# Splitting the last weight tile of two output projections by token tile

## The chip, the cores and the metric

One Trainium2 chip, one of its NeuronCores. The metric is the device time of one execution in microseconds (us); lower is better. Engines are named as in the profile: PE (TensorE matmuls), PEld (its weight loads), DVE (VectorE), ACT (ScalarE), POOL (GpSimd), SP (SyncE, which here issues nearly all DMA transfers).

## The reference

256 tokens, model width 1024, two layers, all in float32. Each layer is a mixer (retention in the first, dilated attention in the second) followed by a routed mixture of 32 experts:

```
for layer in range(DEPTH):
    xn = rmsnorm(h, mixer_norm[layer])
    mix = retention(...) if layer == 0 else dilated_attention(...)
    h = h + mix                                    # mix ends in  y @ w_out
    hn = rmsnorm(h, ffn_norm[layer])
    h = h + hier_moe(hn, ...)                      # router, then 2 of 32 experts per token

grp_logits = xt @ w_grp + b_grp                    # 4 columns
exp_logits = xt @ w_exp + b_exp                    # 32 columns
hid = silu(xk @ w_gate[e]) * (xk @ w_up[e]);  hid @ w_down[e]
```

All 32 experts' weights are read: 3 x 2 MB each and layer.

## The kernel before, in words

The residual `h` lies in SBUF as two token tiles of 128 tokens (t = 0, 1) by 1024 columns. Semaphores order five instruction streams that are written out by hand, one per engine; an engine runs its stream in order.

**End of the mixer.** The output projection takes its weights in tiles of 2 MB: four in layer 1 (`project_out`, L823), two in layer 2 (`wo_step`). A tile holds 4 rows of 128 inputs. For each row r, token tile t and half nh of the output columns, `three_passes` issues three matmuls of 128x512 (lines L380 to L382: high and low parts of both operands). A tile is so 4 x 2 x 2 x 3 = 48 matmuls, in the order row, token tile, half. Each (t, nh) sums in a PSUM bank of its own. When a bank is complete DVE adds it to `h` (`add_out_dve`, L857) and counts `s_h` up. At its end the tile counts `s_used` up, which tells SP that the tile's buffer is free.

**Norm and router.** ACT sums the squares of token tile 0 (`ffn_norm_act`, L396), DVE those of tile 1 (L409). PE turns `h` (not yet normed) into `xT` by 16 transposes in four batches (`raw_transpose_pe`, L443): batches 0 and 1 are token tile 0, batches 2 and 3 tile 1. Batches 0, 1, 2 are copied from PSUM by ACT (L399), batch 3 by DVE (L413). `route_pe` multiplies `xT` by the router's weights (L1116; 16 matmuls, which the trace counts as 32), and DVE takes the logits out (L1168). From there a chain of small DVE steps picks group and experts. In parallel ACT takes a root (L401), DVE the reciprocal (L418), and ACT writes the normed `hn_by_k` (L404).

**Experts.** 8 groups of 4 experts. Per group PE gathers the tokens (L1323), then runs gate, up and down matmuls (L1375, L1414, L1433). The weights go through a ring of 10 slots of 2 MB. SP's list of loads is fixed: the first ten tiles (n = 0 to 9) are loaded while the mixer ends, each as soon as the memory under its slot is free; n = 8 and 9 wait for the end of the last projection tile. Load n = 10 waits until PE has used tile 0, the first quarter of the first group's gate weights (`gate_by_rows`, L1375), and so on.

Of the kernel before, what the change touches and what calls it, by code (L numbers as in the profile page):

```python
# [30 lines left out]
ACT = mybir.ActivationFunctionType  # L31
AX = mybir.AxisListType.X

P = 128
D = 1024
S = 256
TT = S // P
KD = D // P
# [125 lines left out]
def build(nc, x, ret_w_in, ret_w_out, kv_norm, w_kv, k_norm, dil_wq, q_norm, dil_wo, rel_bias,  # L164
# [4 lines left out]
    with ctx:  # L169
# [24 lines left out]
        h = place("h", H_AT, [P, TT, D])  # L194
        hn = place("hn", HN_AT, [P, TT, D])
        hn_by_k = place("hn_by_k", HN_AT, [P, TT, KD, P])
        xT = place("xT", WORK_AT, [P, KD, S])
        work = place("work", WORK_AT, [P, WORK])
# [17 lines left out]
        stat = sb("stat", [P, 3, 2 * RET_H])  # L216
# [63 lines left out]
        s_used = sem("ring_tiles_used")  # L280
# [55 lines left out]
        def row_halves(n, rows, r):  # L336

            def row(view, k, at):
                return view.rearrange("p (k c) -> p k c", k=k)[:, at, :]

            each = rows // 2
            return row(hi_piece(n, r // each), each, r % each), row(lo_tile(n), rows, r)
# [32 lines left out]
        def half_ready(pe, n, half):  # L375
            pe.wait_ge(s_lo, splits_done(n, half))

        def three_passes(out, left, right, first, last):

            nc.tensor.matmul(out, left[0], right[0], start=first, stop=False)  # L380
            nc.tensor.matmul(out, left[0], right[1], start=False, stop=False)  # L381
            return nc.tensor.matmul(out, left[1], right[0], start=False, stop=last)  # L382
# [7 lines left out]

        def ffn_norm_act(act, i):
            nc.scalar.activation(root_of_no_use[0:1, i:i + 1], ident[0:1, 0:1], ACT.Sqrt)
            act.wait_ge(s_h, H_DONE[i] - 2)
            nc.scalar.activation(hn[:, 0, :], h[:, 0, :], ACT.Square, accum_out=stat[:, 0, 0:1]).then_inc(s_sq, 1)  # L396
            for b in range(3):
                act.wait_ge(s_tp, 4 * i + b + 1)
                nc.scalar.copy(raw_T(b), raw_bank(b)).then_inc(s_xT_act, 1)  # L399
            act.wait_ge(s_var, i + 1)  # L400
            nc.scalar.activation(stat[:, 2, 0:TT], stat[:, 1, 0:TT], ACT.Sqrt).then_inc(s_std, 1)  # L401
            act.wait_ge(s_rstd, i // 2 + 1)
            for t in range(TT):
                nc.scalar.mul(hn_by_k[:, t, :, :], h[:, t, :].rearrange("p (c k) -> p k c", k=KD),  # L404
                              stat[:, 1, t:t + 1]).then_inc(s_hn, 1)

        def ffn_norm_dve(dve, i):
            dve.wait_ge(s_h, H_DONE[i])
            nc.vector.tensor_tensor_reduce(out=hn[:, 1, :], in0=h[:, 1, :], in1=h[:, 1, :], scale=1.0,  # L409
                                           scalar=0.0, op0=ALU.mult, op1=ALU.add,  # L410
                                           accum_out=stat[:, 0, 1:2]).then_inc(s_sq, 1)
            dve.wait_ge(s_tp, 4 * i + 4)
            nc.vector.tensor_copy(raw_T(3), raw_bank(3)).then_inc(s_xT_dve, 1)  # L413
            dve.wait_ge(s_sq, TT * (i + 1))
            nc.vector.tensor_scalar(stat[:, 1, 0:TT], stat[:, 0, 0:TT], 1.0 / D, EPS,
                                    ALU.mult, ALU.add).then_inc(s_var, 1)
            dve.wait_ge(s_std, i + 1)
            nc.vector.reciprocal(stat[:, 1, 0:TT], stat[:, 2, 0:TT]).then_inc(s_rstd, 1)  # L418
            dve.wait_ge(s_rstd, i // 2 + 1)
# [10 lines left out]
        def raw_bank(b):  # L430

            return bank[RAW_BANKS[b]].rearrange("p (k s) -> p k s", k=4)

        def raw_T(b):

            return xT[:, 4 * (b % 2):4 * (b % 2) + 4, b // 2 * P:(b // 2 + 1) * P]

        def raw_transpose_pe(pe, i):
            for b in range(4):
                if b % 2 == 0:  # L440
                    pe.wait_ge(s_h, H_DONE[i] - 2 + b)
                for k in range(4):
                    last = nc.tensor.transpose(bank[RAW_BANKS[b]][:, k * P:(k + 1) * P],  # L443
                                               h[:, b // 2, 4 * (b % 2) + k::KD], ident)
                last.then_inc(s_tp, 1)
# [131 lines left out]

        SPLIT_NORMS = (0, 2)  # L580
        tp_bank = (bank[0], bank[1], bank[6], bank[7])
        s_xT_act = sem("xT_batches_by_act")
        s_xT_dve = sem("xT_batches_by_dve")

        def batches_done(i, b, by_act):

            before = sum(((4, 3, 8, 3) if by_act else (4, 1, 8, 1))[:i])
            return before + (b + 1 if by_act or i in SPLIT_NORMS else 1)

        def transpose_pe(pe, i, overflow=None):  # L590
            if i == 0:
# [233 lines left out]
        def project_out(pe, first, tiles, rows, lhs, done, ready):  # L825


            kt = tiles * rows
            for j in range(tiles):
                for r in range(rows):  # L830
                    w = row_halves(first + j, rows, r)
                    k = j * rows + r
                    if k in ready:
                        pe.wait_ge(*ready[k])
                    if r % (rows // 2) == 0:
                        half_ready(pe, first + j, r // (rows // 2))
                    for t in range(TT):
                        for nh in range(2):
                            last = three_passes(bank[2 + 2 * t + nh],
                                                [v[:, k, t * P:(t + 1) * P] for v in lhs],  # L840
                                                [v[:, nh * 512:(nh + 1) * 512] for v in w],
                                                k == 0, k == kt - 1)
                            if k == kt - 1 and (t, nh) != (1, 1):
                                last.then_inc(done, 1)
                last.then_inc(s_used, 1)

        def add_out_dve(dve, first, tiles, done, banks=(2, 3, 4, 5)):

# [256 lines left out]
        def route_pe(pe, layer):  # L1105
            s = m[layer]
            i = 1 + 2 * layer
            pe.wait_ge(s_wg, layer + 1)
            turned = [bank[2][t * 64:t * 64 + MG + NE, 0:P] for t in range(TT)]
            for k in range(KD):  # L1110
                if k % 4 == 0:
                    pe.wait_ge(s_xT_act, batches_done(i, 2 if k == 0 else 1, True))
                if k == 4:
                    pe.wait_ge(s_xT_dve, batches_done(i, 3, False))
                for t in range(TT):
                    last = nc.tensor.matmul(turned[t], w_route[:, k, :], xT[:, k, t * P:(t + 1) * P],  # L1116
                                            start=(k == 0), stop=(k == KD - 1))
            last.then_inc(s["logits"], 1)
            pe.wait_ge(s["logits"], 2)
            for t in range(TT):  # L1120
                rows = slice(t * 64, t * 64 + MG + NE)
                last = nc.tensor.matmul(bank[3 + t][:, 0:MG + NE], logits_turned[rows, :], ident[rows, rows],
                                        start=True, stop=True)
            last.then_inc(s["logits"], 1)

            keep_warm(7)
            pe.wait_ge(s_chosen, layer + 1)
            A = rt[:, 0:64].rearrange("p (t e) -> p t e", t=TT)
            nc.tensor.matmul(bank[4][:, 0:64], tri, rt[:, 0:64], start=True, stop=False)
            nc.tensor.matmul(bank[4][:, 32:64], ones, A[:, 0, :], start=False, stop=True).then_inc(s["ranked"], 1)  # L1130

            nc.tensor.matmul(bank[5][:, 0:32], ones, A[:, 0, :], start=True,
                             stop=False).then_inc(s["over"]["used"], 1)
            nc.tensor.matmul(bank[5][:, 0:32], ones, A[:, 1, :], start=False, stop=True).then_inc(s["ranked"], 1)
            keep_warm(1)
# [616 lines left out]
        def dilated_pe(pe):  # L1752
# [204 lines left out]
            for pr in range(LATE, PAIRS):  # L1957
                values(pr)
                wo_step(2 * (pr - LATE) + 2)
                wo_step(2 * (pr - LATE) + 3)  # L1960
            for s in range(10, 32):
                wo_step(s)

        def dilated_act(act):
            act.wait_ge(s_tables, TABLES)
# [365 lines left out]
        @block.tensor  # L2331
        def _(pe):
            pe.wait_ge(s_one, 2)
            for _ in range(12):
                nc.tensor.matmul(bank[7][:, 0:P], rt[:, 0:P], rt[:, P:2 * P], start=True, stop=True)
            transpose_pe(pe, 0)
            retention_pe(pe)
            raw_transpose_pe(pe, 1)
            route_pe(pe, 0)
            overflow = moe_engine(pe, 0, group_pe)  # L2340
            transpose_pe(pe, 2, overflow)
            keep_warm(2, 5)
            dilated_pe(pe)
            raw_transpose_pe(pe, 3)
            route_pe(pe, 1)
            moe_engine(pe, 1, group_pe)

# [22 lines left out]
```

## Time and profile before

| | |
|---|---|
| time, median of 3 runs | 1398.99 us (1398.92 to 1400.33) |
| span of the profiled execution | 1398.8 us; the page gives no separate time for it |
| busy: PE, DVE, ACT | 1075.8, 439.9, 343.5 us |
| DMA | 489.02 MB, mean 350 GB/s |
| last projection tile, layer 1 | 201.50 to 212.55 us |
| last projection tile, layer 2 | 936.11 to 947.16 us |

The span is made of four stages in turn: mixer of layer 1 (to about 212 us), experts of layer 1 (to about 650 us), mixer of layer 2 (to about 947 us), experts of layer 2. The change lies at the two seams from mixer to experts. Read a seam by what ends each wait in it, and the expert stage by how full the DMA engines are.

### The profile page before, as it was taken

How to read it: one execution, taken by the hardware profiler on the slowest of the kernel's cores; microseconds unless marked ns; L12 is line 12 of the kernel's file. 1: busy time of each engine (PE TensorE's matmuls, PEld its weight loads, DVE VectorE, ACT ScalarE, POOL GpSimd, SP SyncE). 2: the span in 40 equal slices, each digit the busy share in tenths (PEclk: the TensorE clock that was granted, in tenths of full speed). 3: DMA queues.
4: the chain of work that ended last, by engine and by line, in shares of the span. 5: the costliest groups of instructions: out<-in, count | busy, mean ns of one | idle time of the engine just before them, and what ended most of it. 6: DMA issues, size and time to landing. Idle time of an engine off the chain costs nothing.

```text
span 1398.8 us, 15978 instructions
## 1 busy us (share of the span) xinstructions
PE 1075.8 (77%) x6816; PEld 624.8 (45%) x6816; DVE 439.9 (31%) x863; ACT 343.5 (25%) x563; POOL 65.2 (5%) x120
## 2 busy tenths in 40 slices
PE   8999999666547666587999999999666646666586
PEld 8887885222212122132788877775222212122131
DVE  6845526010100101002876666736010100101001
ACT  4334524100001000011655555534100001000010
POOL 2000000000000000000300016300000000000000
PEclk9999999878888788899999999999988879788889
DMA  9655589999999999999755547699999999999997
GB/s 340 237 180 181 221 339 348 427 427 427 429 427 428 427 427 428 427 424 399 220 186 180 180 153 165 169 378 414 430 427 427 428 428 427 427 429 427 428 422 295
DMA packets 75785, 489.02 MB, mean 350 GB/s; under 512 B 6112, under 2 KB 6320, under 8 KB 51136
## 3 DMA queue, kind: packets, MB, share of 16 engines
q1 hardware_dynamic: 71296, 480.53, 84.6%
q0 software_dynamic: 4000, 7.36, 2.8%
q8 instruction: 56, 0.92, 0.3%
q10 hardware_dynamic: 416, 0.07, 0.0%
q14 instruction: 17, 0.14, 0.0%
HBM read 486.77 MB, written 1.17 MB: 349 GB/s over the span
## 4 chain that ended last, share of the span: by engine, by line
DMA 46%; PE 45%; DVE 3%; ACT 2%; issue 1%; SPq 1%; POOL 0%; DVEq 0%; ACTq 0%
DMA ring<-in_exp_up 11%; PE quad L1414 9%; DMA ring<-in_exp_gate 9%; PE quad L380 8%; PE quad L382 8%; PE quad L381 8%; DMA ring<-in_exp_down 6%; PE quad L1433 5%; DMA ring_more<-in_exp_down 5%; DMA ring_rows<-in_exp_up 4%; DMA ring_more<-in_exp_up 2%; DMA ring_rows<-in_exp_gate 2%; DMA ring_more<-in_exp_gate 2%; DMA ring_rows<-in_exp_down 2%; DMA ring<-in_ret_w_in 2%; PE bank L1323 1%
## 5 line engine op out<-in xcount | busy, mean ns | idle before, releaser
L1414 PE MATMUL quad<-ring,work 128*32 128x512 f32 x1136 | 246.3, 704 | 100.1 <-DMA ring_rows<-in_exp_up 24.9
L1414 PE MATMUL quad<-ring_more,work 128*32 128x512 f32 x512 | 186.8, 710 | 57.8 <-DMA ring<-in_exp_up 31.3
L1433 PE MATMUL quad<-ring,work 128*32 128x512 f32 x576 | 138.4, 723 | 57.4 <-DMA ring<-in_exp_down 21.8
L1566 DVE TENSOR_TENSOR work<-work,quad 128x512 f32<-128x512 f32 x16 | 11.0, 688 | 495.7 <-PE quad L1414 437.8
L1433 PE MATMUL quad<-ring_more,work 128*32 128x512 f32 x336 | 115.0, 706 | 58.9 <-DMA ring<-in_exp_down 58.0
L1414 PEld LDWEIGHTS quad<-ring,work 128*32 128x32 f32 x1136 | 61.0, 126 | 196.9 <-issue 186.9
L1575 DVE TENSOR_TENSOR h<-h,bank 128x512 f32<-128x512 f32 x64 | 44.0, 688 | 264.8 <-PE bank L1484 264.8
L1414 PEld LDWEIGHTS quad<-ring_more,work 128*32 128x32 f32 x512 | 42.7, 127 | 120.6 <-issue 113.0
L1503 ACT ACTIVATE work<-bank,gains 128x128 f32<-128x128 f32 x128 | 37.0, 368 | 227.1 <-PE bank L1323 227.1
L362 DVE TENSOR_TENSOR lo_b<-ring,hi_b 128x2048 fp32r<-128x2048 f32 (+1 forms) x40 | 86.2, 2181 | 15.9 <-ACT hi_b L356 15.9
L1433 PEld LDWEIGHTS quad<-ring,work 128*32 128x32 f32 x576 | 33.8, 130 | 108.5 <-issue 105.5
L1414 PE MATMUL quad<-ring_rows,work 128*32 128x512 f32 x144 | 79.6, 712 | 0.0
L380 PE MATMUL quad<-hi_b,x_hi 128*128 128x512 f32 x192 | 77.5, 404 | 0.0
L1323 PEld LDWEIGHTS bank<-work,hn_by_k 128*128 128x128 f32 x512 | 59.7, 191 | 39.1 <-issue 38.7
L1323 PE MATMUL bank<-work,hn_by_k 128*128 128x128 f32 x512 | 65.8, 281 | 12.2 <-DVE h L1575 12.2
L382 PE MATMUL quad<-hi_b,x_lo 128*128 128x512 f32 x192 | 75.0, 391 | 0.0
L381 PE MATMUL quad<-lo_b,x_hi 128*128 128x512 f32 x192 | 74.9, 390 | 0.0
L362 DVE TENSOR_TENSOR ring_lo<-ring,ring_hi 128x2048 fp32r<-128x2048 f32 (+1 forms) x32 | 67.8, 2155 | 20.7 <-ACT ring_hi L356 20.6
L1515 ACT COPY work<-bank 128x512 f32<-128x512 f32 x16 | 9.4, 587 | 264.1 <-PE bank L1426 264.1
L356 ACT CAST hi_b<-ring 128x2048 fp32r<-128x2048 f32 (+1 forms) x40 | 71.3, 1816 | 3.5 <-PE quad L382 2.9
L1433 PEld LDWEIGHTS quad<-ring_more,work 128*32 128x32 f32 x336 | 26.9, 127 | 100.3 <-issue 97.6
L356 ACT CAST ring_hi<-ring 128x2048 fp32r<-128x2048 f32 (+1 forms) x32 | 56.2, 1799 | 54.0 <-PE quad L382 41.7
(341 smaller groups left out, 1825.1 us busy)
## 6 DMA issues: line engine op xcount, KB each, us to landing
ring<-in_exp_gate SPq DMA_DIRECT2D x39, 2048.0 KB, 29.2
ring<-in_exp_up SPq DMA_DIRECT2D x39, 2048.0 KB, 29.2
ring<-in_exp_down SPq DMA_DIRECT2D x34, 2048.0 KB, 28.4
ring_more<-in_exp_gate SPq DMA_DIRECT2D x20, 2048.0 KB, 27.7
ring_more<-in_exp_down SPq DMA_DIRECT2D x19, 2048.0 KB, 28.0
ring_more<-in_exp_up SPq DMA_DIRECT2D x18, 2048.0 KB, 29.2
ring<-in_w_kv SPq DMA_DIRECT2D x12, 2048.0 KB, 8.7
ring<-in_ret_w_in SPq DMA_DIRECT2D x11, 2048.0 KB, 8.8
```

The lines of the kernel that those rows point to most:

```text
L356: nc.scalar.copy(hi_piece(n, half), ring[:, slots_in_order[n], cols]).then_inc(s_hi, 1)
L362: nc.vector.tensor_tensor(lo_tile(n)[:, cols], ring[:, slots_in_order[n], cols], hi_piece(n, half).bitcast(F32), ALU.subtract).then_inc(s_ ...
L380: nc.tensor.matmul(out, left[0], right[0], start=first, stop=False)
L381: nc.tensor.matmul(out, left[0], right[1], start=False, stop=False)
L382: return nc.tensor.matmul(out, left[1], right[0], start=False, stop=last)
L1323: last = nc.tensor.matmul(bank[b][:, col * M:(col + 1) * M], hn_by_k[:, t, k, :], m_sel[:, t, 0:M], start=(t == 0), stop=(t == TT - 1))
L1414: last = nc.tensor.matmul(bank[2 + kind][rows, :], m_x[:, k, rows], w[e][:, kk * FF:(kk + 1) * FF], start=(k == 0), stop=(k == KD - 1))
L1433: last = nc.tensor.matmul(bank[4 + nh][rows, :], m_hidT[:, k * P + e * SLOTS:k * P + (e + 1) * SLOTS], w[e][:, at:at + 512], start=(k == 0 ...
L1503: last = nc.scalar.mul(m_x[:, k, 0:M], bank[b][:, col * M:(col + 1) * M], gains[:, 1 + 2 * layer, k:k + 1])
L1515: nc.scalar.copy(m_hidT[:, :], bank[7]).then_inc(s["hidT_ready"], 1)
L1566: V.tensor_tensor(m_hid[0:M, :], m_sg[0:M, :], bank[3][0:M, :], ALU.mult).then_inc(s["hid_ready"], 1)
L1575: V.tensor_tensor(hs, hs, bank[t], ALU.add).then_inc(s["h_added"] if over else s_h, 1)
```

## The change

In both projections the last tile runs all its matmuls of token tile 0 first and then those of token tile 1. Before the third row of the second half PE transposes batches 0 and 1. The router's 8 matmuls of token tile 0 come next, then batches 2 and 3, then the 8 router matmuls of tile 1. ACT copies all four batches; its squares go to a spare piece of `work` since the old place is still read by the projection. DVE copies none.

```diff
-            nc.scalar.activation(hn[:, 0, :], h[:, 0, :], ACT.Square, ...)
-            for b in range(3):
+            nc.scalar.activation(squares_of_no_use, h[:, 0, :], ACT.Square, ...)
+            for b in range(4):
                 act.wait_ge(s_tp, 4 * i + b + 1)
                 nc.scalar.copy(raw_T(b), raw_bank(b)).then_inc(s_xT_act, 1)
...
-            dve.wait_ge(s_tp, 4 * i + 4)
-            nc.vector.tensor_copy(raw_T(3), raw_bank(3)).then_inc(s_xT_dve, 1)
...
-        def raw_transpose_pe(pe, i):
-            for b in range(4):
+        def raw_transpose_pe(pe, i, batches):
+            for b in batches:
...
+            for j in range(tiles - 1):          # project_out, layer 1
                 for r in range(rows):
                     for t in range(TT):
+                        last = row(j, r, t)
                 last.then_inc(s_used, 1)
+            for r in range(rows):
+                row(tiles - 1, r, 0)
+            for r in range(rows):
+                if r == rows // 2:
+                    raw_transpose_pe(pe, 1, (0, 1))
+                last = row(tiles - 1, r, 1)
+            last.then_inc(s_used, 1)
...
+            for t in range(TT):                 # route_pe
+                if t == 1:
+                    raw_transpose_pe(pe, i, (2, 3))
+                for k in range(KD):
+                    if k % 4 == 0:
+                        pe.wait_ge(s_xT_act, batches_done(i, 2 * t + k // 4))
                     last = nc.tensor.matmul(turned[t], w_route[:, k, :], ...)
...
+            for t in range(TT):                 # last tile of layer 2
+                for r in range(4):
+                    if t == 1 and r == 2:
+                        raw_transpose_pe(pe, 3, (0, 1))
+                    for nh in range(2):
+                        wo_step(16 + 4 * r + 2 * t + nh)
```

PE at the end of the last tile of layer 1, before (`hi_after` and `ring_lo` are the tile's high and low parts, `yT` the projection's input; bank6 to bank1 take the transposes):

```order
L380 MATMUL quad<-hi_after_73,yT_hi_65 128x512
L381 MATMUL quad<-ring_lo_52,yT_hi_65 128x512
L382 MATMUL quad<-hi_after_73,yT_lo_66 128x512
L443 MATMUL bank6<-kept,h_54 128x128 x4
L443 MATMUL bank7<-kept,h_54 128x128 x4
L443 MATMUL bank0<-kept,h_54 128x128 x4
L443 MATMUL bank1<-kept,h_54 128x128 x4
L1116 MATMUL quad<-xT_57,w_route 36x128 x16
L1122 MATMUL quad<-kept,work_58 128x36 x2
```

The same place now; ten of the twelve matmuls after the first two batches are left out:

```order
L382 MATMUL quad<-hi_in_hn_74,yT_lo_66 128x512
L443 MATMUL bank6<-kept,h_54 128x128 x4
L443 MATMUL bank7<-kept,h_54 128x128 x4
L380 MATMUL quad<-hi_after_73,yT_hi_65 128x512
...
L382 MATMUL quad<-hi_after_73,yT_lo_66 128x512
L1126 MATMUL quad<-xT_57,w_route 36x128 x8
L443 MATMUL bank0<-kept,h_54 128x128 x4
L443 MATMUL bank1<-kept,h_54 128x128 x4
L1126 MATMUL quad<-xT_57,w_route 36x128 x8
L1132 MATMUL quad<-kept,work_58 128x36 x2
```

Eight transposes moved ahead of the tile's last twelve matmuls, and eight stand between two halves of the router. ACT at the same place, before:

```order
L396 ACTIVATE hn_55,stat<-h_54 128x1024
L399 COPY xT_57<-bank6 128x4x128
L399 COPY xT_57<-bank7 128x4x128
L399 COPY xT_57<-bank0 128x4x128
L401 ACTIVATE stat<-stat 128x2
L404 ACTIVATE hn_by_k_56<-h_54,stat 128x1024 x2
```

And now:

```order
L398 ACTIVATE work_58,stat<-h_54 128x1024
L401 COPY xT_57<-bank6 128x4x128
L401 COPY xT_57<-bank7 128x4x128
L401 COPY xT_57<-bank0 128x4x128
L401 COPY xT_57<-bank1 128x4x128
L403 ACTIVATE stat<-stat 128x2
L406 ACTIVATE hn_by_k_56<-h_54,stat 128x1024 x2
```

ACT has a fourth copy ahead of its root; on DVE the copy L413 is gone and nothing else has moved.

## Rows read from the trace of the kernel before

**Rows 1.** Windows: busy time per engine, then PE clock, DMA share, GB/s.
```profile
212.00:216.00 4.00, 3.67 (x41) 3.34 (x41) 3.66 (x9) 3.11 (x7) 0.00 (x0) 1.00 0.85 279
224.00:230.00 6.00, 6.00 (x51) 2.88 (x51) 5.05 (x29) 1.46 (x5) 0.00 (x0) 1.00 0.60 195
230.00:650.00 420.00, 269.73 (x1795) 97.34 (x1798) 47.05 (x129) 37.81 (x97) 2.92 (x4) 0.83 1.01 425
961.00:965.00 4.00, 4.00 (x36) 2.32 (x40) 3.45 (x22) 0.66 (x3) 0.00 (x0) 1.00 0.92 307
965.00:1385.00 420.00, 266.66 (x1804) 97.23 (x1803) 46.50 (x126) 37.77 (x97) 0.00 (x0) 0.83 1.01 426
```

**Rows 2.** Timeline of SP's queue: start, us (waits within a row included), DMA issues.
```profile
212.58 0.33 SPq L1041 DMA_DIRECT2D ring<-in_exp_down  x1
212.95 13.73 SPq L1041 DMA_DIRECT2D ring_more<-in_exp_down  x2
...
947.19 0.33 SPq L1041 DMA_DIRECT2D ring<-in_exp_down  x1
947.56 0.43 SPq L1041 DMA_DIRECT2D ring_rows<-in_exp_down  x1
960.96 0.33 SPq L1041 DMA_DIRECT2D ring_more<-in_exp_down  x1
```

**Rows 3.** The chain of waits through the seam of layer 1: start, us, what.
```profile
210.54 1.38 DVE h L857 x2
211.92 0.02 issue
211.94 1.15 ACT hn L396 x2
213.09 1.59 ACT xT L399 x3
214.68 0.14 issue
214.81 1.96 PE quad L1116 x32
216.77 0.03 issue
216.80 0.02 DVEq L1167
216.82 0.04 issue
216.86 0.30 DVE work L1168
```

**Rows 4.** Timeline of PE, layer 1 (the second row here is the tile's last matmul).
```profile
201.50 0.39 PE L380 MATMUL quad<-hi_in_hn,yT_hi 128*128 128x512 f32 x1
...
212.15 0.40 PE L382 MATMUL quad<-hi_after,yT_lo 128*128 128x512 f32 x1
212.39 2.10 PE L443 MATMUL bank<-kept,h 128*128 128x128 f32 x16
214.81 1.94 PE L1116 MATMUL quad<-xT,w_route 128*36 128x128 f32 x32 [0.33 <-ACT xT L399]
...
222.40 2.04 PE L1323 MATMUL bank<-work,hn_by_k 128*128 128x128 f32 x16
```

**Rows 5.** Timeline of PE in layer 2, transposes between projection matmuls.
```profile
910.08 1.03 PE L1861 MATMUL bank<-kept,ring 128*128 128x128 f32 x8
910.87 0.48 PE L380 MATMUL quad<-hi_b,x_hi 128*128 128x512 f32 x1
```

**Rows 6.** Groups by line on PE, 205 to 220 us: busy, mean ns.
```profile
L443 PE MATMUL bank<-kept,h 128*128 128x128 f32 x16 | 2.1, 280 | 0.0
```

**Rows 7.** Timeline of DVE, layer 1.
```profile
210.54 2.74 DVE L857 TENSOR_TENSOR h<-h,quad 128x512 f32<-128x512 f32 x4 [12.86 <-PE quad L382]
213.31 1.23 DVE L409 CUSTOM_DVE_ANT_0 hn<-h 128x1024 f32<-128x1024 f32 x1
215.76 0.18 DVE L1164 TENSOR_SCALAR work<-kept 128x32 f32<-128x32 f32 x1
```

**Rows 8.** Timeline of ACT, layer 1.
```profile
213.02 1.65 ACT L399 COPY xT<-bank 128x512 f32<-128x512 f32 x3
215.32 0.20 ACT L401 ACTIVATE stat<-stat 128x2 f32<-128x2 f32 x1 [0.66 <-DVE stat L415]
215.76 4.20 ACT L404 ACTIVATE hn_by_k<-h,stat 128x1024 f32<-128x1024 f32 x2 [0.23 <-DVE stat L418]
```

More of the change, by code:

```diff
@@ L388, in build @@
         wo = dil_wo[0].rearrange("(k p) n -> p k n", p=P)
+        squares_of_no_use = work[:, 2048:3072]
         def ffn_norm_act(act, i):
@@ L395, in ffn_norm_act @@
             act.wait_ge(s_h, H_DONE[i] - 2)
-            nc.scalar.activation(hn[:, 0, :], h[:, 0, :], ACT.Square, accum_out=stat[:, 0, 0:1]).then_inc(s_sq, 1)
-            for b in range(3):
+            nc.scalar.activation(squares_of_no_use, h[:, 0, :], ACT.Square, accum_out=stat[:, 0, 0:1]).then_inc(s_sq, 1)
+            for b in range(4):
                 act.wait_ge(s_tp, 4 * i + b + 1)
@@ L575, in splits_done @@
             return 2 * dense_index(n) + 2 * sum(f < n for f in FINE) + piece + 1
-        SPLIT_NORMS = (0, 2)
         tp_bank = (bank[0], bank[1], bank[6], bank[7])
@@ L583, in build, with batches_done @@
         s_xT_dve = sem("xT_batches_by_dve")
-        def batches_done(i, b, by_act):
-            before = sum(((4, 3, 8, 3) if by_act else (4, 1, 8, 1))[:i])
-            return before + (b + 1 if by_act or i in SPLIT_NORMS else 1)
+        def batches_done(i, b, by_act=True):
+            return sum(((4, 4, 8, 4) if by_act else (4, 0, 8, 0))[:i]) + b + 1
         def transpose_pe(pe, i, overflow=None):
@@ L828, in project_out, with row @@
             kt = tiles * rows
-            for j in range(tiles):
-                for r in range(rows):
[L831 to L836, printed above, removed]
-                    for t in range(TT):
[L838 to L844, printed above, removed]
-                last.then_inc(s_used, 1)
+            def row(j, r, t):
+                w = row_halves(first + j, rows, r)
+                k = j * rows + r
+                if t == 0 and k in ready:
+                    pe.wait_ge(*ready[k])
+                if t == 0 and r % (rows // 2) == 0:
+                    half_ready(pe, first + j, r // (rows // 2))
+                for nh in range(2):
+                    last = three_passes(bank[2 + 2 * t + nh],
+                                        [v[:, k, t * P:(t + 1) * P] for v in lhs],
+                                        [v[:, nh * 512:(nh + 1) * 512] for v in w],
+                                        k == 0, k == kt - 1)
+                    if k == kt - 1 and (t, nh) != (1, 1):
+                        last.then_inc(done, 1)
+                return last
+            for j in range(tiles - 1):
+                for r in range(rows):
+                    for t in range(TT):
+                        last = row(j, r, t)
+                last.then_inc(s_used, 1)
+            for r in range(rows):
[5 more added lines that the diff above has]
+            last.then_inc(s_used, 1)
         def add_out_dve(dve, first, tiles, done, banks=(2, 3, 4, 5)):
@@ L1109, in route_pe @@
             turned = [bank[2][t * 64:t * 64 + MG + NE, 0:P] for t in range(TT)]
[L1110 to L1115, printed above, removed]
+            for t in range(TT):
[4 more added lines that the diff above has]
+                        pe.wait_ge(s_xT_act, batches_done(i, 2 * t + k // 4))
                     last = nc.tensor.matmul(turned[t], w_route[:, k, :], xT[:, k, t * P:(t + 1) * P],
@@ L1960, in dilated_pe @@
                 wo_step(2 * (pr - LATE) + 3)
-            for s in range(10, 32):
+            for s in range(10, 16):
                 wo_step(s)
+            for t in range(TT):
+                for r in range(4):
+                    if t == 1 and r == 2:
+                        raw_transpose_pe(pe, 3, (0, 1))
+                    for nh in range(2):
+                        wo_step(16 + 4 * r + 2 * t + nh)
         def dilated_act(act):
@@ L2337, in _ @@
             retention_pe(pe)
-            raw_transpose_pe(pe, 1)
             route_pe(pe, 0)
@@ L2343, in _ @@
             dilated_pe(pe)
-            raw_transpose_pe(pe, 3)
             route_pe(pe, 1)
```

## The prediction, made before the changed kernel ran

> **What bounds the kernel now.** I looked first at how full the DMA engines are after each seam. From 230 to 650 us and from 965 to 1385 us their share is 1.01, at 425 and 426 GB/s, while PE's granted clock averages 0.83 of full and PE is busy for 270 of 420 us [rows 1]: both expert stages run at the speed of the weight stream. A shorter seam is worth something only if that stream starts its unbroken run earlier. So I looked next for holes in it. There is one at 224 to 230 us (share 0.60, 195 GB/s) and a smaller one at 961 to 965 us (0.92, 307 GB/s) [rows 1]. SP's queue says what ends them. In layer 1 loads n = 8 and 9 go out at 212.58 and 212.95 us, when the last projection tile ends; the next load is the second in a row that lasts 13.73 us, so it goes out a little before 226.7 us [rows 2], when PE has used the first quarter of gate weights. In layer 2 that load goes out at 960.96 us [rows 2]. What counts is therefore the moment of this first release, one per layer.
>
> It hangs on the seam. The chain of waits there [rows 3]: two adds of token tile 0 (1.38), ACT's squares (1.15), three ACT copies (1.59), 0.14 of issue, 32 router matmuls (1.96), and DVE reads the logits at 216.86. The chain of layer 2 has the same pieces. From the end of the tile's last matmul, 212.15 + 0.40 = 212.55 [rows 4], to that read are 4.31 us. What follows the read (picking experts, gather at 222.40 [rows 4]) isn't touched, so I take the shift of the logits' read as the shift of the release.
>
> **The change, part by part (times of layer 1).**
>
> *Order of the tile.* The same 48 matmuls; one every (212.15 - 201.50)/47 = 0.227 us [rows 4]. Token tile 0 is done after 24 of them, near 207.1 us. DVE adds its two banks at once, 0.685 each (2.74 / 4 [rows 7]), done near 208.0: DVE idles 12.86 us before its adds now [rows 7]. ACT's squares run to about 209.2. All this is hidden under PE's next 24 matmuls. Were it not, PE would wait at the transposes, at 201.50 + 36 x 0.227 = 209.7 us; that leaves 1.7 us to spare.
>
> *Transposes of tile 0 (batches 0, 1) in the stream.* They lengthen the tile. Sixteen take 2.10 us [rows 4]; less the last one's 0.28 of run-through [rows 6], one starts every (2.10 - 0.28)/15 = 0.12, so eight cost 0.97 us. Another eight between projection matmuls cost 910.87 - 910.08 = 0.79 [rows 5], on contiguous data, where these step through `h` by 8; I take 0.97. The tile ends at 213.52. ACT copies the two batches meanwhile, 0.55 each (1.65 / 3 [rows 8]), done near 211.6.
>
> *Router of tile 0.* Half of 1.94 = 0.97 us [rows 4], from the next matmul slot, 0.24 after the last start, 213.36 to about 214.3.
>
> *Adds of tile 1.* The first of them can start 3 matmuls before the end (212.84) and ends at 213.57; the second ends at 213.57 + 0.69 = 214.26. So PE reaches the second eight transposes just as `h` is ready: 214.3.
>
> *Transposes of tile 1, copies, router.* Batch 2 is in PSUM four starts and a run-through later, 214.3 + 3 x 0.12 + 0.38 (0.28, and 0.1 for the first of a kind: 0.48 against 0.40 for a projection matmul behind transposes [rows 4, 5]) = 215.05, batch 3 near 215.5. ACT, idle by then, copies them 215.08 to 215.67 and on to 216.22. Add 0.14 of issue as now [rows 3]; the last 8 of the 32 router matmuls start (1.94 - 0.28)/31 = 0.054 apart (0.28 taken for the run-through, as with the transposes), 7 x 0.054 + 0.28 = 0.65: 217.0. DVE reads the logits 0.1 later, as now [rows 3], at **217.1 instead of 216.86**.
>
> So the tail from last matmul to logits shrinks from 4.31 to 3.6 us, and the tile grows by 0.97: **net +0.25 us in layer 1**. The squares leave the path (1.15), but the adds of tile 1 take their place, and eight transposes move from a place where ACT's squares covered them into PE's own stream, where nothing does.
>
> *Bounds.* If the eight transposes cost 0.79, the shift is +0.07; if the 0.1 for the first of a kind also falls away, -0.1 with rounding. If PE pays the 0.14 of issue at both added switches, +0.5. I use -0.1 to +0.5 per layer, and take 0.2.
>
> *The norm's side path.* ACT's root now stands behind the fourth copy. DVE's squares of tile 1 run 214.3 to 215.6, before 213.31 [rows 7]; the root would start at 216.25 instead of 215.32 [rows 8]. Reciprocal and two DVE constants follow in the same 0.7 us as now (215.32 to 216.03 [rows 7, 8]), to 216.95: 0.15 before the logits' read, so hidden, barely. `hn_by_k` ends at 220.9 instead of 215.76 + 4.20 = 219.96 [rows 8]; the gather that needs it starts at 222.40 [rows 4], so 1.5 us of cover are left. DVE's copy of batch 3 is gone from 0.7 us in which DVE now waits anyway.
>
> *SP's queue.* Loads n = 8 and 9 wait for the end of the tile and go out 1 us later, with load 10 behind them. In layer 1 two tiles of 2.1 MB take 9.9 us at 425 GB/s, which is why the hole comes at 224; it starts a microsecond later and ends with load 10, as before. In layer 2 these loads (947.19, 947.56 [rows 2]) meet a stream that shows no hole until 962, so 1 us of delay is covered by tiles still in flight. No cost, unless load 10 were not what ends the hole: then 1.0 us in layer 1.
>
> *Layer 2* has the same pieces, so 0.2 again. A later release delays the stream in full; an earlier one gains in layer 2 only what is left of its hole: 4 x (426 - 307)/426 = 1.1 us.
>
> **Sum.** The profiled span, 1398.8, + 0.2 + 0.2 = 1399.2. The median of the runs is 0.2 above that span: **1399.4 us**, no change that can be measured. I count as such anything within 0.2%, 2.8 us, which is about what timing this kernel can tell.
>
> **Rivals.**
>
> *The work is nearly free (some gain).* The transposes fall into slots that PE has to spare, and the whole shrinkage of the tail stays: -0.7 per layer (3.6 - 4.31), 1398.99 - 1.4 = **1397.6**. Against it: PE shows no idle slot in its stream of 0.227 us. Even this is within 0.2%. To be faster by over 2.8 us the tail would have to lose 1.4 + 0.97 us of its 4.31 in each layer, to 1.9; one add, the transposes, a copy and a quarter of the router alone make 0.7 + 1.1 + 0.55 + 0.65 = 3.0.
>
> *Transposes run one at a time among the projection's matmuls (slower).* A transpose lasts 0.28 us [rows 6]. Run singly, eight take 2.2 us: the tile ends 1.25 us later than in my sum. The second eight end 1.25 later too, of which 0.27 is covered by the copy of batch 2: 1.0. With the +0.25 that is 2.5 per layer, **1404.0**. It passes 0.2% once a transpose costs over 0.21 us in both places. Against it: eight in 0.79 us in just such a stream [rows 5]. The Trainium skill, "TensorE: Matmul & The Clock Gate", Part 4 (PE-mode transpose), gives about 275 ns for a 128x128 transpose within a kernel; read as a price per transpose it yields this rival. The trace agrees with the figure as a duration, not as a spacing.
>
> *The norm's side path or `hn_by_k` ends last (slightly slower).* It decides from 0.15 us more than I have on the root's path. If the fourth copy ran 0.5 us later, 0.35 per layer: **1400.1**.
>
> *The delayed ring loads count in full (slightly slower).* +1.0 in layer 1: **1400.4**.
>
> **How the numbers follow.** My forecast 0.68; nearly free 0.12; side path 0.1; ring loads 0.06; single transposes 0.04. The range holds the first four with the spread of the runs before (1398.92 to 1400.33): 1397.6 to 1400.9, and leaves out some 0.15. All but the last lie within 0.2%: same 0.94; slower 0.04; faster 0.02, for something that I don't see.
>
> **What would show it.** Right: the last matmul of the tile near 213.5 and 948.1 us, the logits' read at 217.1 and 951.7, ACT's squares near 208 to 209.2, gather near 222.6, load 10 at nearly its old time, and a chain that now runs last matmul, adds of tile 1, transposes, ACT copy, router. Wrong: a PE gap at the first eight transposes (the adds come too late), more than 1.1 us between the matmuls around them, router matmuls waiting for a copy of tile 0, or a hole in the stream after 230 or 965 us.

## The result, and the profile after

The changed kernel took 1402.87 us (median of 12 runs, 1402.02 to 1403.76), the kernel before beside it 1399.36 (1398.92 to 1401.06). The ratio is 1.0022, 95% interval 1.0014 to 1.0029: about 3.1 us slower (2.0 to 4.1). I had forecast +0.4 us and a range that ended at 1400.9. The profiled span is 1401.0 us.

Windows of the changed kernel: busy time per engine, PE clock, DMA share, GB/s.

```profile
212.00:216.00 4.00, 4.00 (x30) 3.33 (x28) 2.77 (x5) 0.22 (x1) 0.00 (x0) 1.00 0.70 225
224.00:230.00 6.00, 6.00 (x53) 3.65 (x56) 5.21 (x29) 1.88 (x6) 0.00 (x0) 1.00 0.37 97
230.00:650.00 420.00, 266.38 (x1796) 97.41 (x1792) 48.31 (x138) 37.80 (x97) 2.91 (x4) 0.84 1.01 424
961.00:965.00 4.00, 4.00 (x34) 2.30 (x33) 3.58 (x19) 1.25 (x4) 0.00 (x0) 1.00 0.78 330
965.00:1385.00 420.00, 264.93 (x1820) 98.15 (x1820) 50.21 (x148) 38.42 (x99) 0.00 (x0) 0.84 1.00 425
```

Both expert stages still run at the speed of the stream (share 1.01 and 1.00). The hole ahead of them has grown: 97 GB/s at 224 to 230 us instead of 195 [rows 1]. SP's queue shows why:

```profile
213.26 0.33 SPq L1051 DMA_DIRECT2D ring<-in_exp_down  x1
213.63 14.65 SPq L1051 DMA_DIRECT2D ring_more<-in_exp_down  x2
...
965.21 0.33 SPq L1051 DMA_DIRECT2D ring_more<-in_exp_down  x1
```

Load n = 10 ends the row at 213.63 + 14.65 = 228.28 us, where it was 226.68, and in layer 2 it goes out at 965.21 instead of 960.96 [rows 2]. Of these 4.25 us, 1.83 arise in the seam of layer 2; 2.42 are there before its last projection tile starts (938.53 against 936.11). That is more than the first seam's shift, but single profiled executions differ there: in e3 below, which takes as long as the kernel before, this tile starts at 938.01. The chain of waits of layer 1 (start, us, what) leads there:

```profile
213.00 0.23 PE quad L382
213.23 1.87 PE quad L1126 x16
215.09 0.66 PE bank L443 x4
...
215.78 0.59 ACT xT L401
...
216.41 1.95 PE quad L1126 x16
...
218.46 0.30 DVE work L1178
```

Before, the adds of token tile 0, the squares, three copies and one router of 1.96 stood there [rows 3]. Adds and squares are off the chain, as meant, but two router halves now stand on it, and each takes what the whole router took. PE's timeline says the same, with the tile's first and last matmul:

```profile
201.27 0.39 PE L380 MATMUL quad<-hi_in_hn,yT_hi 128*128 128x512 f32 x1
...
209.44 1.04 PE L443 MATMUL bank<-kept,h 128*128 128x128 f32 x8
210.23 0.48 PE L380 MATMUL quad<-hi_after,yT_hi 128*128 128x512 f32 x1
...
212.84 0.39 PE L382 MATMUL quad<-hi_after,yT_lo 128*128 128x512 f32 x1
213.16 1.94 PE L1126 MATMUL quad<-xT,w_route 128*36 128x128 f32 x16
215.03 1.16 PE L443 MATMUL bank<-kept,h 128*128 128x128 f32 x8
216.41 1.94 PE L1126 MATMUL quad<-xT,w_route 128*36 128x128 f32 x16 [0.23 <-ACT xT L401]
```

Sixteen matmuls, as the trace counts them, in 1.94 us, twice, where there were 32 in 1.94 [rows 4]. The code tells what else differs. The router's output for token tile t lies on PSUM partitions 64t to 64t + 35 (`bank[2][t * 64:...]`): the two token tiles write two separate sets of partitions, which I call two column groups (of the PE array's columns). Before, the inner loop went over t, so neighbouring matmuls alternated between two groups; now eight in a row use one. A row of the kernel before that I had not read shows the effect of alternating. Here are its groups by line at 205 to 220 us (busy, mean ns of one):

```profile
L1116 PE MATMUL quad<-xT,w_route 128*36 128x128 f32 x32 | 1.9, 273 | 0.3 <-ACT xT L399 0.3
L1116 PEld LDWEIGHTS quad<-xT,w_route 128*36 128x36 f32 x32 | 1.7, 113 | 0.5 <-issue 0.5
```

32 weight loads of 113 ns are 3.6 us of work, yet they fill only 1.7 us: about two ran at a time. The same groups in the changed kernel:

```profile
L1126 PE MATMUL quad<-xT,w_route 128*36 128x128 f32 x32 | 3.9, 274 | 0.2 <-ACT xT L401 0.2
L1126 PEld LDWEIGHTS quad<-xT,w_route 128*36 128x36 f32 x32 | 3.3, 113 | 0.8 <-ACT xT L401 0.4 <-issue 0.4
```

Single matmuls and loads last as long as before (273 and 113 ns); what is nearly gone is their overlap: 3.6 us of loads now fill 3.3.

**The yardstick.** To compare kernels I take, in layer 1, the time from the first matmul of the last projection tile to the first DVE step behind the turned logits (L1171 before, L1181 now). Before, that step starts at 217.67: 217.67 - 201.50 = 16.17 us; in the changed kernel 219.27 - 201.27 = 18.00, so +1.83. Layer 2 gives 16.17 (952.28 - 936.11) and 18.00 (956.53 - 938.53). Twice +1.83 is 3.7 us, against the measured 3.1 (2.0 to 4.1).

### The profile page after: what moved, and what is told of

Same layout as the page of the kernel before. It is cut to its first block, busy times and chain, and to the rows that moved or that the text cites. A ratio compares the mean times of both kernels' runs of the same rounds, so it can differ in the third digit from the quotient of the medians.

```text
span 1401.0 us, 15976 instructions
## 1 busy us (share of the span) xinstructions
PE 1073.1 (77%) x6816; PEld 626.4 (45%) x6816; DVE 439.1 (31%) x861; ACT 344.3 (25%) x565; POOL 65.0 (5%) x120
## 4 chain that ended last, share of the span: by engine, by line
PE 46%; DMA 45%; DVE 3%; ACT 2%; SPq 1%; issue 1%; POOL 0%; DVEq 0%; ACTq 0%
PE quad L1424 9%; DMA ring<-in_exp_gate 8%; DMA ring<-in_exp_up 8%; DMA ring<-in_exp_down 8%; PE quad L380 8%; PE quad L382 8%; PE quad L381 8%; PE quad L1443 6%; DMA ring_rows<-in_exp_up 4%; DMA ring_more<-in_exp_down 4%; DMA ring_more<-in_exp_up 2%; DMA ring_more<-in_exp_gate 2%; DMA ring_rows<-in_exp_gate 2%; DMA ring_rows<-in_exp_down 2%; DMA ring<-in_ret_w_in 2%; PE bank L1333 1%
## 5 line engine op out<-in xcount | busy, mean ns | idle before, releaser
L1424 PE MATMUL quad<-ring,work 128*32 128x512 f32 x1136 | 240.0, 691 | 101.4 <-DMA ring_rows<-in_exp_up 26.7
L1424 PE MATMUL quad<-ring_more,work 128*32 128x512 f32 x512 | 182.5, 690 | 57.8 <-DMA ring<-in_exp_up 32.0
L1443 PE MATMUL quad<-ring,work 128*32 128x512 f32 x576 | 139.4, 734 | 61.1 <-DMA ring<-in_exp_down 23.4
L1443 PE MATMUL quad<-ring_more,work 128*32 128x512 f32 x336 | 114.2, 703 | 58.9 <-DMA ring<-in_exp_down 58.9
L1424 PE MATMUL quad<-ring_rows,work 128*32 128x512 f32 x144 | 76.7, 689 | 0.0
```

Of the source, the lines that this page charges most:

```text
L1424: last = nc.tensor.matmul(bank[2 + kind][rows, :], m_x[:, k, rows], w[e][:, kk * FF:(kk + 1) * FF], start=(k == 0), stop=(k == KD - 1))
L1443: last = nc.tensor.matmul(bank[4 + nh][rows, :], m_hidT[:, k * P + e * SLOTS:k * P + (e + 1) * SLOTS], w[e][:, at:at + 512], start=(k == 0 ...
```

## The experiments

Theory P: the loss is the pairing of the router's matmuls in two column groups. Rival G: it is the growth of the tile by transposes, with the added switches between kinds of work on PE. W and O in the expectations are lesser rivals of single runs; their figures are judged with the others. The first four expectations are in us, for a kernel before of about 1399.4; on the chip of those four it took 1401.05 us (median), so I compare differences.

| kernel | yardstick, us | against before | twice that | measured difference, us (95%) |
|---|---|---|---|---|
| before | 217.67 - 201.50 = 16.17 | | | |
| changed | 219.27 - 201.27 = 18.00 | +1.83 | +3.7 | +3.1 (2.0 to 4.1) |
| changed, again | 219.06 - 201.06 = 18.00 | +1.83 | +3.7 | +3.5 (2.2 to 4.8) |
| e1, router by token tile alone | 218.51 - 201.40 = 17.11 | +0.94 | +1.9 | +1.8 (0.4 to 3.1) |
| e2, changed, paired router | 218.07 - 201.01 = 17.06 | +0.89 | +1.8 | +1.5 (0.3 to 2.8) |
| e3, tile order alone | 217.63 - 201.46 = 16.17 | 0.00 | 0.0 | 0.0 (-1.4 to 1.3) |
| e4, before, one column group | 219.89 - 201.62 = 18.27 | +2.10 | +4.2 | +4.5 (2.9 to 6.2) |
| e5, token tile over two groups | 218.47 - 201.05 = 17.42 | +1.25 | +2.5 | +3.2 (2.0 to 4.5) |
| e7, the same, one turn | 218.25 - 201.68 = 16.57 | +0.40 | +0.8 | +0.7 (-0.6 to 2.1) |
| e8, version meant to gain | 217.29 - 201.36 = 15.93 | -0.24 | -0.5 | -1.0 (-2.2 to 0.3) |

The last column is ratio minus 1, times the median of the kernel before on the same chip. All of the seam's shifts, doubled, fall inside the measured intervals. In layer 2 each kernel's yardstick is the same to 0.01 us.

**e1: the kernel before, router by token tile.** Nothing else is changed.

```diff
-            for k in range(KD):
-                ...
-                for t in range(TT):
+            for t in range(TT):
+                for k in range(KD):
```

> The kernel before with one edit: the router's 16 matmuls in the order token tile, then k, in place of k, then token tile; nothing else moves. Theory P (pairing): in the old order two neighbours write different column groups of the array (token tile 0 at partitions 0 to 35, tile 1 at 64 to 99) and run together; in the new order each half costs the 1.94 us that the whole did. The router then takes about 3.9 us instead of 1.94; it can start 0.4 us earlier (it needs only the first copies), so the logits' read comes 1.6 us later per layer: about 1402.6 us. Rival G (the tile's growth by eight transposes and what hangs on it, late ring loads included): the router order costs nothing by itself: 1399.0 to 1399.5. Rival W (the halves are slow in the changed kernel because each waits for copies between its matmuls): the first half here also waits for its copies, but not more than now; 1399.4 to 1400.

Measured: ratio 1.0013 (1.0003 to 1.0022). The router starts a little sooner and lasts 3.28 us instead of 1.94:

```profile
214.31 3.28 PE L1116 MATMUL quad<-xT,w_route 128*36 128x128 f32 x32
```

A mere change of order costs 0.94 us per layer. G's figure, no loss, is outside the interval, and W's, up to 0.6 us of loss, reaches only the interval's lower end. The changed kernel's profile speaks against W too: ACT has copied tile 0's batches by 211.15 us (210.07 + 1.08), 2 us before that tile's router half starts, and the half still takes 1.94 us. P has the sign and the cause, but its 1402.6 (3.2 us of loss) was too much: 3.28 us is less than two unpaired halves.

**e2: the changed kernel with the router paired again.** Batches 2 and 3 first, then all router matmuls with t innermost.

```diff
-            for t in range(TT):
-                if t == 1:
-                    raw_transpose_pe(pe, i, (2, 3))
-                for k in range(KD):
+            raw_transpose_pe(pe, i, (2, 3))
+            for k in range(KD):
+                ...
+                for t in range(TT):
```

> The changed kernel with one edit: batches 2 and 3 are transposed first and then the router runs once over all k with both token tiles side by side, as before. The tile order, the eight transposes in the stream and the early squares stay. Theory P: 32 router matmuls in 1.94 us again; logits' read at about 0.8 us after that of the kernel before (tile longer by 0.9, adds, transposes and one copy in a row, router), against 1.8 in the changed kernel: about 1399.4 + 1.6 = 1401.0. Rival G: stays at 1402.5 to 1403. Rival W: between, as the waits are fewer: 1401.5.

Measured: ratio 1.0011 (1.0002 to 1.0020), 1.5 us, as P had it (1.6); G's 3.1 to 3.6 is outside, W's 2.1 inside.

```profile
212.58 0.39 PE L382 MATMUL quad<-hi_after,yT_lo 128*128 128x512 f32 x1
213.84 1.13 PE L443 MATMUL bank<-kept,h 128*128 128x128 f32 x8 [0.87 <-DVE h L867]
215.20 1.94 PE L1125 MATMUL quad<-xT,w_route 128*36 128x128 f32 x32 [0.23 <-ACT xT L401]
```

32 matmuls take 1.94 us again, in the changed tile, and half of the loss is gone: +0.89 instead of +1.83. In this arrangement the other half is G's share. From the end of the tile's last matmul (212.97) to the logits' read at 217.26 are 4.29 us, against 4.31 before [rows 3, 4]: PE waits 0.87 us for the adds of tile 1, which have taken the place of the squares, and nothing is shorter. So the tile's growth (0.92: last matmul 11.57 us after the first, against 10.65 [rows 4]) counts in full. The split of the router was to pay for it.

**e3: tile order alone.** The kernel before with the last tile by token tile and the squares in the spare place; all transposes behind the tile, router paired.

```diff
+            for r in range(rows):
+                row(tiles - 1, r, 0)
+            for r in range(rows):
+                last = row(tiles - 1, r, 1)
```

> The kernel before with the tile order alone: the last tile runs token tile 0 first, squares go to the spare place; all 16 transposes stand behind the tile and the router stays paired. Theory P: the squares leave the path, but the copies wait for transposes that start at the tile's end as before, so the logits' read moves by less than 0.3 us: 1399.0 to 1399.7. Rival G has no transposes in the stream and no late ring loads here: the same. If the tile's order itself cost something (weights or banks), it would show: over 1400.5.

Measured: ratio 1.0000 (0.9990 to 1.0009); the router runs `x32` in 1.94 us at 214.77, and the yardstick is that of before. Neither the order of the tile nor the squares' new place costs anything in the seam. They gain nothing either, though ACT's squares are now done by 209 us:

```profile
212.98 1.65 ACT L401 COPY xT<-bank 128x512 f32<-128x512 f32 x3 [4.01 <-PE bank L445]
```

ACT waits for the transposes, and the copies start 11.52 us after the tile's first matmul (212.98 - 201.46), just as before (213.02 - 201.50 [rows 8, 4]). In the kernel before, squares and first transposes were ready at nearly the same moment, so the 1.15 us of squares in its chain were worth nothing by themselves.

**e4: the kernel before, both token tiles in one column group.** Order as before, t innermost, but both outputs on partitions 0 to 35, each in its own bank; DVE takes them out in two copies.

```diff
-            turned = [bank[2][t * 64:t * 64 + MG + NE, 0:P] for t in range(TT)]
+            turned = [bank[2 + t][0:MG + NE, 0:P] for t in range(TT)]
```

> The kernel before with the router's old order (k, then token tile), but both token tiles at partitions 0 to 35, each in a PSUM bank of its own, so that the same columns of the array serve both; DVE takes the logits out in two copies instead of one. It tells order from place. Theory P as stated (different column groups let neighbours overlap): the router takes 3.9 us and one DVE copy of about 0.25 us is added: 1.9 + 0.2 per layer, about 1403.6. Theory O (it is the alternation between two outputs that overlaps, not the place in the array): 1.94 us, and only the DVE copy counts: 1399.9.

Measured: ratio 1.0032 (1.0021 to 1.0044), 4.5 us; P's figure was 4.2, O's 0.5.

```profile
214.93 3.65 PE L1116 MATMUL quad<-xT,w_route 128*36 128x128 f32 x32 [0.32 <-ACT xT L399]
```

With the order untouched and only the partitions changed, 1.94 becomes 3.65 us. So it is the column group, not the order, that halves the time. The second PSUM bank that e4 brings in is not the cause: in the changed kernel all outputs lie in one bank and are as slow, and in e8 below they lie in two and are fast. (3.65 - 0.27)/31 = 0.109 us from one matmul to the next, against (1.94 - 0.27)/31 = 0.054 in two groups. The yardstick moves 2.10: 1.71 in the router and 0.39 behind it, where the second copy (0.21 later) stands and the matmuls that turn the logits take 0.63 instead of 0.42 us.

**e5: the changed kernel, each token tile over two column groups.** Even and odd k go to partitions 0 and 64; the two partial sums are added by four turning matmuls.

```diff
-                    last = nc.tensor.matmul(turned[t], ..., start=(k == 0), stop=(k == KD - 1))
+                    last = nc.tensor.matmul(turned[t][k % 2], ..., start=(k < 2), stop=(k >= KD - 2))
```

> The changed kernel, but each token tile's eight router matmuls alternate between column groups 0 and 64 (even and odd k), and their two partial sums are added when the logits are turned; that takes one DVE copy (about 0.3 us) and two small matmuls more. Theory P (a half took 1.94 us because all its matmuls stood in one column group): each half takes about 1.0 to 1.1 us; DVE takes the logits out 1.3 to 1.6 us per layer earlier than in the changed kernel, some 0.5 of it is given back by the extra copy and matmuls, and about 1 us per layer stays: ratio to the kernel before near 1.0007 (1.0 to 1.0015). Rival G (the transposes in the stream and the added switches are the loss): the halves keep 1.94 us, the extra work adds 0.5 us per layer: ratio near 1.003.

Measured: ratio 1.0023 (1.0014 to 1.0032), the time that G foresaw and P did not.

```profile
212.94 1.07 PE L1126 MATMUL quad<-xT,w_route 128*36 128x128 f32 x16
...
215.33 1.12 PE L1126 MATMUL quad<-xT,w_route 128*36 128x128 f32 x16 [0.23 <-ACT xT L401]
```

Its DVE rows:

```profile
216.57 0.29 DVE L1184 COPY work<-quad 100x128 f32<-100x128 f32 x1 [0.20 <-PE quad L1126]
...
218.47 0.42 DVE L1188 SCALAR_TENSOR_TENSOR work<-quad,stat,b_route 128x36 f32<-128x36 f32 x2 [1.42 <-PE quad L1138]
```

The halves do fall to 1.07 and 1.12 us, as P said, and the logits are read 15.52 us after the tile's first matmul (216.57 - 201.05) instead of 17.19: 1.67 sooner, where I had expected 1.3 to 1.6. But my extra copy and extra matmuls ate the gain: from that read to the next step are 1.90 us, where the changed kernel has 0.81 (219.27 - 218.46). I had allowed 0.5 for this; it was 1.1. What is left, 0.58 per layer, is less than the timing can tell. By its time alone this run decides nothing.

**e6: the changed kernel again**, on the chip of e5.

> The changed kernel once more, on the same chip as the run with column groups alternating, as its yardstick. Both theories: ratio to the kernel before near 1.0022 (1.0012 to 1.003); two router halves of 1.94 us per layer, and the logits' read 17.2 us after the first matmul of the last tile in both layers.

Measured: ratio 1.0025 (1.0016 to 1.0034); all seam times as in the first profile.

**e7: e5 without its extra work.** One turning matmul over 100 partitions with the identity twice adds the partial sums, and tile 0's logits are copied ahead.

```diff
+            nc.vector.tensor_tensor(two_ident[:, :], ident[:, 0:MG + NE], ident[:, 64:64 + MG + NE], ALU.add)
...
+                last = nc.tensor.matmul(bank[3 + t][:, 0:MG + NE], m_hid[rows, t * P:(t + 1) * P],
+                                        two_ident[rows, :], start=True, stop=True)
```

> The changed kernel with the eight router matmuls of a token tile alternating between column groups 0 and 64, as in the run before it, but the two partial sums of a token tile are added by one turning matmul over 100 partitions (its right operand holds the identity twice), and the copy of token tile 0's logits is made before tile 1's are ready. So nothing is added behind the router. Theory P (the lost pairing is what a half costs too much): halves of about 1.1 us, the logits of tile 1 taken out 15.5 us after the first matmul of the last projection tile (17.2 in the changed kernel, 15.36 before), the first step behind their turning 16.2 to 16.5 us after it (18.0 and 16.17); ratio to the kernel before 1.0003 (0.9994 to 1.0012), so the change's loss is gone. Rival G (transposes in the stream and added switches): ratio near 1.002, that step near 18.

Measured: ratio 1.0005 (0.9996 to 1.0015), yardstick 218.25 - 201.68 = 16.57.

```profile
213.57 1.07 PE L1128 MATMUL quad<-xT,w_route 128*36 128x128 f32 x16
214.57 1.16 PE L444 MATMUL bank<-kept,h 128*128 128x128 f32 x8
215.96 1.12 PE L1128 MATMUL quad<-xT,w_route 128*36 128x128 f32 x16 [0.23 <-ACT xT L402]
```

Its DVE rows:

```profile
216.53 0.17 DVE L419 RECIPROCAL stat<-stat 128x2 f32<-128x2 f32 x1 [0.69 <-ACT stat L404]
...
216.82 0.17 DVE L1177 TENSOR_SCALAR work<-kept 128x32 f32<-128x32 f32 x1
217.03 0.29 DVE L1180 COPY work<-quad 100x128 f32<-100x128 f32 x1
217.24 0.28 DVE L1182 COPY work<-quad 100x128 f32<-100x128 f32 x1
218.25 0.42 DVE L1185 SCALAR_TENSOR_TENSOR work<-quad,stat,b_route 128x36 f32<-128x36 f32 x2 [0.73 <-PE quad L1134]
```

With the pairing back, the changed kernel can't be told from the kernel before, with all else of the change in place: P holds, G falls as the whole explanation. The step is 0.07 us later than I had expected at most: DVE comes to the copies from the reciprocal and the two constants with no idle time between, and this run adds the copy of tile 0's logits at that place. The router ends at 215.96 + 1.12 = 217.08; with the 0.11 to the read that the kernel before has, tile 1's logits could have been read at 217.19 instead of 217.24. So by a small margin DVE's own stream ends last here.

**e8: a version meant to gain.** e3 with e7's router by token tile.

```diff
             for t in range(TT):
                 for k in range(KD):
+                    last = nc.tensor.matmul(turned[t][k % 2], w_route[:, k, :], ...)
```

> A version meant to gain: the last tile in token tile order and the squares elsewhere, all sixteen transposes behind the tile as before, router by token tile with the two column groups shared by even and odd k, so that the router of token tile 0 starts without waiting for a copy of tile 1. Theory P: both halves together in about 2.1 us from 12.9 us after the tile's first matmul, logits taken out near 15.0 to 15.1 us after it (15.36 before), first step behind the turning near 15.8 to 16.0 (16.17): 0.2 to 0.35 us per layer gained, ratio 0.9996 (0.9987 to 1.0005), not to be told from no change by the time alone. Rival G: the router by token tile costs as in the run with token order (3.28 us), that step near 17.

Measured: ratio 0.9993 (0.9984 to 1.0002).

```profile
214.28 1.94 PE L1130 MATMUL quad<-xT,w_route 128*36 128x128 f32 x32
```

And the first DVE step behind the turned logits:

```profile
217.29 0.42 DVE L1187 SCALAR_TENSOR_TENSOR work<-quad,stat,b_route 128x36 f32<-128x36 f32 x2 [0.73 <-PE quad L1136]
```

The router by token tile takes 1.94 us when each token tile uses both groups. In the trace the seam is 0.24 us shorter than before, as expected; the time is lower by about 1 us, but its interval (-2.2 to 0.3) still holds no change.

## Why the prediction was wrong

What the prediction gave for the points of the seam of layer 1, from the first matmul of the tile (201.50 in its working), beside the changed kernel and e7, in us:

| point | predicted | changed | e7 |
|---|---|---|---|
| tile's last matmul ends | 12.02 | 11.96 | 11.96 |
| router of tile 0 starts | 11.86 | 11.89 | 11.89 |
| `h` of tile 1 ready | 12.76 | 12.69 | 12.69 |
| second transposes start | 12.8 | 13.76 | 12.89 |
| copies of tile 1 end | 14.72 | 15.58 | 14.71 |
| second router half ends | 15.5 | 17.08 | 15.40 |
| logits (of tile 1) taken out | 15.6 | 17.19 | 15.56 |

**Failed: the router's price.** Two terms broke, for one reason. "Half of 1.94 = 0.97 us" for tile 0 measured 1.94 (+0.97), and sent PE to the second transposes 1.07 us after `h` was ready (215.03 against 212.59 + 1.37 = 213.96), where I had them meet. "The last 8 of the 32 router matmuls start 0.054 apart" measured 0.11 in one group; by the table the stretch from the end of the copies to the end of the router became 17.08 - 15.58 = 1.50 instead of 0.78 (+0.72). The two make up the miss of 1.59 per layer, less 0.1 by which the steps between them were shorter. So the chain runs through the router of token tile 0, where the prediction had the adds of tile 1. I took a rate from a mix of two token tiles and applied it to one. 113 ns per weight load and 32 of them in 1.7 us stood in the trace and would have told that about two ran side by side, and so that the rate may need the mix. I also gave no rival in which the router's time doesn't divide, and none of my signs of being wrong looked at the length of a half. The one sign that showed, a hole after 965 us (175 GB/s and a share of 0.69 at 965 to 968 us), tells that the stream starts late, not why.

**Right: the mechanism around it.** The last column shows it: with the pairing restored every point lies within 0.1 of the forecast, and the sum's +0.25 per layer came out at +0.20 for the logits' read (15.56 against 15.36). Another 0.20 of e7's +0.40 on the yardstick lies behind the read, where the turning matmuls over 100 partitions take 0.64 instead of 0.42 us.

**Right: the transposes in the stream.** Eight took 0.79 us (210.23 - 209.44), the bound that I had from layer 2 [rows 5], and the tile grew by 0.92, 0.05 less than the term. The rival of transposes run singly is refuted: 0.28 us is a duration, 0.1 the spacing. The Trainium skill's figure of about 275 ns ("TensorE: Matmul & The Clock Gate", Part 4, PE-mode transpose) agrees with that duration. e2 shows that without a cheap split router this growth is not paid back.

**Right: no wait at the first transposes**, and ACT's squares are hidden (207.63 to 208.69).

**Right: the norm's side path is not last**: DVE idles 1.00 us ahead of the logits' read. Most of that is the late router. With the halves back at 1.07 and 1.12 us, e5's DVE still idles 0.20 us there, near the 0.15 of the prediction. In e7 it does not idle, but only because the added copy of tile 0's logits stands in that place.

**Ring loads: not needed.** Loads n = 8 and 9 went out 0.68 us later; the prediction had 1. A further microsecond would put the changed kernel at 4.7 and e2 at 2.8: above or at the ends of their intervals (4.1 and 2.8), though within that of the changed kernel's repeat (4.8). e1 and e2 can be compared more directly. Load n = 8 of e1, then of e2:

```profile
212.48 0.33 SPq L1041 DMA_DIRECT2D ring<-in_exp_down  x1
213.00 0.33 SPq L1051 DMA_DIRECT2D ring<-in_exp_down  x1
```

Counted from the tile's first matmul it goes out after 11.08 us in e1 (from 201.40) and after 11.99 in e2 (from 201.01). The yardsticks of the two are alike (17.11 and 17.06), and with its later loads e2 measured +1.5, e1 +1.8. A cost of 1 us is unlikely, though the intervals don't exclude it.

**Right in kind: what a shift is worth.** In all ten profiles load n = 10 ends its row 9.01 us after the yardstick's step in layer 1 (228.28 - 219.27 in the changed kernel) and goes out 8.68 us after it in layer 2 (965.21 - 956.53). The doubled shifts of the variants, from -0.5 to +4.2, agree with their times. A shift that counted in one layer alone would give 2.1 for e4 and 1.8 for the changed kernel, below their intervals (2.9 and 2.0). So both layers count, nearly in full as far as intervals of 1 to 1.6 us to either side can tell.

The Trainium skill has the rule that I missed. "TensorE: Matmul & The Clock Gate", Why this matters for your kernels, says that matmuls with few output rows run at the same time when their outputs lie in distinct column groups; its example has 32 rows. The trace agrees for the 36 rows here: 0.054 against 0.109 us from one to the next. Its Part 3 (The mechanism) also says that a weight load overlaps with a running matmul only where the row groups differ; the paragraph ahead of that excepts loads into a background buffer, which no run here can tell apart. Here all router matmuls use all 128 rows. Still, 1.7 us of loads lie within the 1.94 us of matmuls, and loads of 113 ns begin 0.054 apart when the column groups differ; the measurement decides.

## What to carry to other kernels

When a group of matmuls is split, its time divides only if each part keeps what made it fast. Compare the sum of the weight loads' durations with the time they fill, and look at the partitions of the outputs, before halving a row. A loop order that looks neutral (token tile inside or outside) made 3.28 us of 1.94 here, for outputs of 36 rows. If it must change, the pairing can be kept by spreading the contraction over two column groups and adding the partial sums in a matmul that is there anyway.

## What the runs showed of the hardware that I had not expected

**Pairing at a switch.** In e1 the 32 matmuls take 3.28 us, though only the step from one token tile to the other changes the group. Slices of 0.2 us of that line (time busy, number of matmuls that run in the slice, clock, DMA) show where:

```profile
215.40:215.60 0.20, 0.20 (x4) 1.00 0.95 410
215.60:215.80 0.20, 0.20 (x6) 1.00 1.73 655
215.80:216.00 0.20, 0.20 (x8) 1.00 0.38 164
216.00:216.20 0.20, 0.20 (x7) 1.00 1.15 492
216.20:216.40 0.20, 0.20 (x5) 1.00 1.27 492
```

Around the switch PE has 6 to 8 matmuls in flight per slice, and 4 or 5 in the slices before and after. When alternating, in the kernel before, a slice has 8 or 9:

```profile
215.20:215.40 0.20, 0.20 (x9) 1.00 1.16 410
```

By these counts the first matmuls of the second token tile ran beside the last of the first; e1's router took 0.37 us less than e4's 3.65.

**A clock drop that has no answer yet.** In e3's profile the granted clock was 0.51 at 244 to 247 us, the lower of its two levels (1.2 GHz), after PE had been busy 1.34 of 3 us:

```profile
241.00:244.00 3.00, 1.34 (x12) 0.71 (x12) 2.45 (x9) 0.59 (x1) 0.00 (x0) 1.00 1.02 294
244.00:247.00 3.00, 3.00 (x20) 0.85 (x16) 0.62 (x2) 0.00 (x0) 0.00 (x0) 0.51 0.96 250
```

In the kernel before, also after 1.34 of 3 us, the same stretch kept 1.00:

```profile
244.00:247.00 3.00, 3.00 (x32) 0.91 (x28) 0.64 (x3) 0.00 (x0) 0.00 (x0) 1.00 1.01 414
```

e4 shows such a drop at 247 to 250 us (0.52), and e5 one over 244 to 250 us (0.70 and 0.73). What decides it I did not find. Each is in a single profiled execution; the timed ones of e3 took as long as those of the kernel before.
